# Moving a weight difference and five convolution taps on VectorE around the merging of block inverses

**Profile.** One profiled execution on the slowest core, in us unless ns is written; L12 is line 12 of the kernel. 1 busy time (PEld: TensorE's weight loads), 2 busy tenths in 40 slices (PEclk: granted clock), 3 DMA queues, 4 the chain that ended last, 5 costly groups with the idle time before them and its releaser, 6 DMA issues. The chain is left out here.

```text
span 1468.5 us, 19174 instructions; the slowest of 8 cores (1456.2 to 1468.5 us)
## 1 busy us (share of the span) xinstructions
PE 1277.5 (87%) x7127; PEld 1093.0 (74%) x7127; DVE 839.8 (57%) x1724; ACT 604.7 (41%) x1445; POOL 251.6 (17%) x156
## 2 busy tenths in 40 slices
PE   3999999999999999993978778888888889897866
PEld 1778888888888888883856667777777778786755
DVE  5432256225522553236577687768696868687723
ACT  4344333433334334342243453535454536354422
POOL 1311112111211121103243221011111010101103
PEclk9999999999999999996979889989898989898778
DMA  7502210122102201213222231212121212121002
GB/s 204 89 30 58 59 44 29 46 57 58 44 29 64 69 29 29 59 45 114 65 72 49 58 76 33 54 33 69 33 69 33 69 33 57 45 54 41 11 29 86
DMA packets 75139, 81.77 MB, mean 56 GB/s; under 512 B 30848, under 2 KB 59656, under 8 KB 74792
## 3 DMA queue, kind: packets, MB, share of 16 engines
q1 hardware_dynamic: 75048, 80.55, 20.8%
HBM read 70.31 MB, written 10.22 MB: 55 GB/s over the span
## 5 line engine op out<-in xcount | busy, mean ns | idle before, releaser
L554 PE MATMUL bank<-h_hi,w_hi 128*128 128x512 f32 x672 | 275.6, 410 | 5.5 <-POOL w_lo L2095 5.5
L554 PE MATMUL bank<-h_hi,w_lo 128*128 128x512 f32 x672 | 265.4, 395 | 0.0
L554 PE MATMUL bank<-h_lo,w_hi 128*128 128x512 f32 x672 | 264.2, 393 | 0.0
L2095 POOL TENSOR_TENSOR w_lo<-w_raw,w_hi 128x1024 fp32r<-128x1024 f32 (+1 forms) x64 | 149.7, 2342 | 617.4 <-ACT w_hi L1730 617.4
L1167 DVE SCALAR_TENSOR_TENSOR arena<-bank,arena 128x384 f32<-128x384 f32 (+2 forms) x96 | 51.7, 538 | 250.7 <-PE bank L625 250.5
L554 PEld LDWEIGHTS bank<-h_hi,w_hi 128*128 128x128 f32 x672 | 128.0, 190 | 29.4 <-issue 6.2
L554 PEld LDWEIGHTS bank<-h_hi,w_lo 128*128 128x128 f32 x672 | 127.3, 189 | 28.0
L554 PEld LDWEIGHTS bank<-h_lo,w_hi 128*128 128x128 f32 x672 | 128.0, 190 | 23.0
L1730 ACT ACTIVATE w_hi<-w_raw 128x1024 fp32r<-128x1024 f32 (+1 forms) x88 | 90.0, 1025 | 71.8 <-PE bank L554 43.4
L1767 ACT ACTIVATE arena<-bank 128x512 f32<-128x512 f32 (+1 forms) x96 | 50.4, 524 | 147.8 <-PE bank L637 147.4
L582 PE MATMUL bank<-h_hi,w_hi 128*128 128x512 f32 x240 | 102.8, 428 | 6.2 <-ACT arena L1863 3.8
(11 more groups left out here) (240 smaller groups left out, 2472.3 us busy)
## 6 DMA issues: line engine op xcount, KB each, us to landing
w_raw<-d_wA SPq DMA_DIRECT2D x40, 512.0 KB, 3.9
w_raw<-d_wB SPq DMA_DIRECT2D x40, 512.0 KB, 3.8
arena<-d_xT SPq DMA_DIRECT2D x16, 512.0 KB, 8.0
arena<-gate_rows SPq DMA_DIRECT2D x24, 256.0 KB, 4.5
arena<-xch SPq DMA_DIRECT2D x8, 528.0 KB, 4.2
xch<-arena SPq DMA_DIRECT2D x4, 528.0 KB, 5.9
xch<-arena SPq DMA_DIRECT2D x8, 264.0 KB, 4.6
arena<-bias_copies SPq DMA_DIRECT2D x16, 128.0 KB, 7.5
```

The costliest lines, as they stand in the source:

```text
L554: mm = pe.matmul(ps_proj[n][:, :], wt, ht, start=(r == 0), stop=(r == per - 1))
L2095: pool.tensor_tensor(w_lo[:, b, 0:n], w_raw[:, b, 0:n], w_hi[:, b, 0:n].bitcast(F32), ALU.subtract).then_inc(w_lo_done, 1)
```

**Old kernel.**

- median of 3 runs: 1469.4 us (1466.6 to 1472.02)
- profiled execution's own time: 1470.76 us
- its span, slowest core (core 5): 1468.5 us
- spans of all cores: 1456.2 to 1468.5 us
- mean granted TensorE clock of the cores: 0.932 to 0.941
- TensorE busy, core 5: 1277.5 us (87%)
- VectorE busy, core 5: 839.8 us (57%)
- ScalarE busy, core 5: 604.7 us (41%)
- GpSimd busy, core 5: 251.6 us (17%)

**Task.**

```python
def gated_deltanet_mixer(h, w_in, conv_w, A_log, dt_bias, out_norm_w, w_out):
    proj = h @ w_in
    qkv = jax.nn.silu(centred_conv(proj[..., :3 * DN_WIDTH], conv_w))   # 5 taps
    ...
    q = l2_normalize(qkv[..., :DN_WIDTH].reshape(shp)) * (DN_HEAD_DIM ** -0.5)
    k = l2_normalize(qkv[..., DN_WIDTH:2 * DN_WIDTH].reshape(shp))
    v = qkv[..., 2 * DN_WIDTH:].reshape(shp)
    ...
def chunk_gated_delta(q, k, v, beta, g):
    ...
    A = jnp.where(strict, jnp.einsum('bhncd,bhnsd->bhncs', kb, kc) * decay, 0.0)
    rhs = jnp.concatenate([vb, kb * jnp.exp(gc)[..., None]], axis=-1)
    sol = lax.linalg.triangular_solve(A, rhs, left_side=True, lower=True, unit_diagonal=True)
    ...
    def step(state, xs):
        v_new = u_i - jnp.einsum('bhcd,bhde->bhce', w_i, state)
        out = jnp.einsum('bhcd,bhde->bhce', qd_i, state) + jnp.einsum('bhcs,bhse->bhce', qk_i, v_new)
        state = state * jnp.exp(gl_i)[..., None, None] + jnp.einsum('bhcd,bhce->bhde', kd_i, v_new)
        return state, out
```

**Modification.** On VectorE the second sums of the first two groups move behind the weight difference and the first two taps of the values' convolution. The third and fourth tap, which stood behind the write of group 0, move into recurrence step 0, and the fifth moves from step 0 to step 1. The token factors, which stood behind the write of group 1, stand behind the write of group 2. The work itself is the same. The last head has no following one, so nothing changes in it; the first has no weight difference there, and the other heads up to the seventh have all that is moved.

```diff
-                for g in range(2):
-                    add_rows(g, second_made, 6, second_out)
                 if h and more:
                     split(B0 + 4 * (h + 2) + 1, 1)
                 if more:
                     convolve(h + 1, 2, 0, 2)
+                for g in range(2):
+                    add_rows(g, second_made, 6, second_out)
                 for g in range(UNIT_GROUPS):
                     dve.wait_ge(fin_made, G0 + (g + 1))
...
                     mv.then_inc(fin_out, 1)
                     if g == 0:
                         add_rows(2, second_made, 6, second_out)
-                    if more and g == 0:
-                        convolve(h + 1, 2, 2, 2)
-                    elif more and g == 1:
-                        token_factors(h + 1)
                 if more:
+                    token_factors(h + 1)
                     for half in range(2):
                         make_low(h + 1, half)
...
                 def background(i, part):
                     if not more:
                         return
-                    if i == 0 and part:
+                    if (i, part) == (0, 1):
+                        convolve(h + 1, 2, 2, 2)
+                    if (i, part) == (1, 0):
                         convolve(h + 1, 2, 4, 1)
```

**Effect.** New time over old: 0.9926, so faster.

The changed kernel takes 1459.05 us (median) against 1471.67 us for the kernel before in the runs made beside it: ratio 0.9926, 95% interval 0.9905 to 0.9946. The same kernel timed again with the experiments gave 0.9951 (0.9935 to 0.9967). It is faster, by 0.5 to 0.7%. The ratios and their intervals compare fast executions alone, while the medians are over all executions, a few of them slower at a lower granted clock.

A forecast was written before the change was run, and what follows sets the result against it. The prediction took the time at which the next head's low is ready, releasing fills and substitution, as the bound: 7 x 2.2 = 15 us gained, 14 kept, giving 1455 us, range 1446 to 1464.

The forecast's parts named there:

- its sum from there (2.2 us per head): Merging's end: products for the next head's low start near 1037.7 instead of 1039.93, releasing fills and substitution; 2.2 us passes on.
- The filled idle time: Merging, VectorE: split of 1.22 us and two taps fill 3.3 us idle, passing it by up to 0.5; TensorE delayed some 0.2.
- The taps moved into the recurrence: Recurrence steps 0 and 1: taps 2, 3 and 4 fall where VectorE waits for TensorE anyway; little of the gain back.
- What the prediction kept for losses: Whole kernel: seven heads at 2.2 us give 15 us, of which 14 are kept.
- the clock only as a way to slower: Recurrence step 0: taps delay its first update, with the granted clock dropping longer; part of the slower case, slower 0.04.
- The way to slower that it named: Merging: first second sum, late by about 1.8 us, holds TensorE's products in all seven heads; slower 0.04.

The follow-up runs named there:

- the second part alone: Changed kernel with the second sums back ahead of weight difference and taps 0 and 1; taps 2 to 4 and token factors stay moved: 1460.07 us, ratio 0.9942.

**Why the prediction was right, and which of its terms were off.**

**The main cause.** The kernel is faster because VectorE, which runs its queue in order, now reaches the last group's write in the merging about when its products are ready. Before, it idled 3.3 us per head for the second sums, then was behind with two taps, a write and the token factors, and TensorE waited 3.5 us for it. With the change this wait is 0.8 us. What passes on is the time at which the next head's `low` is finished, since the projection fills and the next substitution wait for it: summed over seven heads and averaged over the cores, it comes 13.1 us earlier counted from each head's start. Of this, 4.1 us are given back behind it. The ratio is 0.9926 (0.9905 to 0.9946), and 0.9951 (0.9935 to 0.9967) when timed again.

**It's when `low` is ready that counts.** The prediction took its sum from there (2.2 us per head), and not from TensorE's wait for the write (2.7 us less). With only the token factors, 0.9 us of VectorE work, put back from behind the last write into VectorE's idle time ahead of it, TensorE's wait for the write stays at 0.8 us, `low` comes 0.9 us earlier, and the kernel takes 1446.4 instead of 1461.04 us. So a wait that ends in the chain later than the one that was removed decides. By the trace it is visible at once: TensorE's wait for the write fell by 2.7 us, and one of 2.1 us before its first fill took up part of it, where there had been 0.5 us, as this line of the kernel before shows (core 5, third head):

```profile
1043.17 0.80 PE L582 MATMUL bank<-h_hi,w_hi 128*128 128x512 f32 x1 [0.51 <-DVE arena L1445]
```

**The filled idle time.** Step: the weight difference and two taps go into 3.3 us of idle time and may be late by a little. Right in six heads: measured from the start of the head, `low` is ready 2.2 us earlier (154.0 instead of 167.2 us for the six), the figure forecast, and the recurrence's first product, which follows the last write, starts 3.1 us earlier, as forecast for that write. In the first of the seven heads this step failed. TensorE ran the second products at the full clock there, and on core 5 VectorE began the second sum of the first group 1.10 us after those products had started. With two taps ahead of it (1.29 and 1.28 us) it began 2.90 us after them; TensorE idled 1.25 us for the late sum, which reached the last products 1.55 us later as a mean of the cores. That head won nothing up to `low` (24.5 us, before 24.4). It had less idle time to fill, 1.3 us before the change (0.64 us twice) and not 3.3. The prediction had read one head whose products ran partly at the half clock, and took its idle time for that of all. With the second sums left at their old place and only the other moves made, this head's `low` came 1.6 us earlier than before (22.8 us), so it is the order of sums and taps that cost the head its gain. Over seven heads the last products start 3.7 us later after the second ones, where the prediction had 0.2 us a head, 1.4 us.

```profile
877.69 1.16 PE L931 MATMUL bank<-arena 128*128 128x128 f32 x8 [1.25 <-DVE arena L1496]
```

This line is of TensorE in the changed kernel, core 5, first head: its last products, idle for VectorE's second sum. In the kernel before they started with no idle time, and VectorE's second sums of that head stood behind these short pauses:

```profile
876.39 0.69 DVE L1496 TENSOR_TENSOR arena<-arena,bank 128x512 f32<-128x512 f32 x1 [0.64 <-PE bank L916]
877.72 0.69 DVE L1496 TENSOR_TENSOR arena<-arena,bank 128x512 f32<-128x512 f32 x1 [0.64 <-PE bank L916]
```

**The taps moved into the recurrence.** Step: they fall where VectorE waits for TensorE, and cost little. Right in the six heads with projection fills: from the end of `low` to VectorE's first right-hand side they take 17.9 us in sum, before and with the change, and 18.0 us with these taps at their old places. It failed in the seventh, which has no fills. There VectorE waits for nothing before its first right-hand side, and the two taps delay it by 1.3 us:

```profile
1330.87 0.48 DVE L1570 COPY arena<-bank 128x128 f32<-128x128 f32 x2
1331.26 2.60 DVE L1392 SCALAR_TENSOR_TENSOR arena<-arena,conv_w 128x1024 f32<-128x1024 f32 x2
1333.78 0.60 DVE L1559 SCALAR_TENSOR_TENSOR arena<-bank,arena 128x128 f32<-128x128 f32 x2
```

These are VectorE's copies, the taps and the first right-hand side in the changed kernel, core 5; before, one tap of 1.28 us stood there. The stretch behind `low` of this head took 39.0 us instead of 37.5, and 37.6 with the taps put back.

**What the prediction kept for losses.** It added up a gain of 15 us and took 1 us off for losses. Behind `low` 4.1 us were lost: 1.5 us in the seventh head, and 2.6 us in the six others (0.43 us each on average, from 0.1 to 1.0 us), all of it in recurrence step 1, between VectorE's first right-hand side and its first state update. There the clock has moved. Before, TensorE's 3.5 us pause came ahead of the recurrence, and its half-clock time began in step 0, 2.9 us of it up to the end of `low`, where TensorE has little to do and then waits anyway. With the change, step 0 runs nearly at the full clock (0.5 us at the half), the pause of 2.1 us comes later, and more of the half clock falls on the fills, 4.3 instead of 3.5 us of the first 8 us behind `low`. These are two windows, before and after, of core 1, these first 8 us in the fourth head, the one that lost most; PEclk is the granted clock in parts of full speed:

```profile
1110.88:1118.88 8.00, 7.95 (x36) 6.86 (x37) 3.27 (x9) 1.16 (x4) 1.83 (x2) 0.78 0.40 82
```

```profile
1108.62:1116.62 8.00, 7.95 (x29) 6.70 (x30) 4.76 (x7) 1.16 (x4) 1.63 (x2) 0.62 0.36 82
```

The columns are TensorE's busy time and (matmuls), then weight loads, VectorE, ScalarE and GpSimd in the same form, the granted clock, the DMA share and GB/s. TensorE is busy throughout in both, and does 36 matmuls at 0.78 but 29 at 0.62. The size fits roughly over six heads. From the kernel before to the changed one, 5.3 us more of these 8 us are at the half clock, and step 1 takes 2.6 us more. From the kernel with the token factors put back to the changed one it is 12.4 us and 5.0 us. For each us more or less at the half clock than in the kernel before, step 1 differs by 0.3 to 0.6 us in the other five profiles, where an engine that is never idle would lose 0.5 us at half speed (an estimate).

What TensorE did ahead of the fall was to pause twice, for the last write and before its first fill. With the change these pauses are 0.8 and 2.1 us, and 4.1 to 4.3 of the 8 us are at the half clock. With the token factors put back they are 0.8 and 1.2 us, and it is 2.1 us. With the weight difference and first taps alone ahead of the sums they are 1.9 and 1.2 us, and it is 4.6 us, so the pause before the fills isn't the only one that counts. The Trainium skill, on the page "TensorE: Matmul & The Clock Gate", in "HAM oscillation — how this bites in real kernels", says that pauses between bursts of matmuls, there for data, send TensorE back to the half clock, so that the next burst starts slow. By that rule the fills behind such pauses would start slow; the traces agree, with the 4.3 and 2.1 us above. The prediction named the clock only as a way to slower, and gave it no price.

**The way to slower that it named** (a late first sum holds TensorE in all seven heads) took place in one head only, and cost 1.3 to 1.6 us there.

**Each half alone would have done it.** The weight difference and the first taps alone ahead of the second sums gave 0.9927 (0.9909 to 0.9944), the other moves alone 0.9942 (0.9923 to 0.9960). They don't add since both remove the same debt: VectorE needs to be free when the last group's products end. After the first half VectorE's own work is the limit again (TensorE waits 1.86 us for the last write), after the second half it is TensorE's products. The prediction's argument for the whole change holds, but it credited to both moves what either gives.

**What stays open.** That the clock is the cause of the loss in step 1 rests on how pauses, granted clock and step times go together in six profiles. A kernel in which only the pause is changed and `low` is ready at the same time was not tried, so of the 14.6 us that the token factors were worth the clock's part is argued and not shown. Why the second part alone shortened the way from the second to the last products by 1.7 us is open too; less half clock went with it. A kernel in which the first head alone keeps its old order was not tried.

**What to carry to other kernels.**

When work is moved in an in-order queue, follow the chain beyond the wait that is to go: the small operation (here 0.9 us of token factors) that is put between the shortened wait and the next release can cost as much as the move gains, and belongs in the idle time ahead of that wait. Look at the first and the last round of a loop apart: here the first ran its products at another clock and had 1.3 us of idle time to fill instead of 3.3, and the last had no filling work, so that two taps moved behind `low` delayed it by 1.3 us. And count idle time that two moves both use only once.

**What the runs showed of the hardware that was not expected.**

Moving 0.9 us of VectorE work ahead of a shortened wait was worth about twice its length in every head. With `low` ready 0.9 us earlier in seven heads (6.5 us), the kernel took 14.6 us less. By the traces 7.2 us of it lie up to the end of `low`. Another 5.0 us lie in recurrence step 1, in which TensorE was busy throughout and had the full clock sooner: 2.1 us at the half clock in the first 8 us, against 4.1 us in the changed kernel beside it. The remaining 2.0 us are close to what two profiles of the same program differ by.

Short pauses of TensorE went with much time at the half clock. Two of 0.8 and 2.1 us, with ten small matmuls between them, were followed by 4.1 to 4.3 us at the half clock within 8 us of fills, and two of 0.8 and 1.2 us by 2.1 us. A 3.5 us pause ahead of recurrence step 0 did less harm than these to the fills (3.5 us of the 8), since 2.9 us of its half clock passed in step 0, where TensorE has little to do.

The time at the half clock also varied between profiles of the same program (4.3 and 4.1 us behind `low`, 26.1 and 26.9 us from the second to the last products in two profiles of the changed kernel), so that single heads of one core can't be compared, only means over cores and sums over heads. The same page of the Trainium skill, in "What's actually happening", says that the number of matmuls that the same kernel runs at the half clock differs between runs. Those two profiles agree.
